# FFN1 of a streaming-encoder layer: the down-projection over pairs of groups in seven chained products, the weight sums by accumulating DMAs

### What is the reference?

```python
def swiglu_ffn(h, w_up, w_down):            # D_MODEL 1024, D_FF 2816, all float32
    a, b = jnp.split(h @ w_up, 2, axis=-1)
    return (jax.nn.silu(a) * b) @ w_down

x = x + 0.5 * swiglu_ffn(rms_norm(x, ffn1_norm), ffn1_w_up, ffn1_w_down)   # FFN1: the change is here
h = rms_norm(x, mix_norm)
proj = h @ w_in                              # convolution, chunked attention, memory attention, gates
...
x = x + y @ w_out
x = x + 0.5 * swiglu_ffn(rms_norm(x, ffn2_norm), ffn2_w_up, ffn2_w_down)
return rms_norm(x, final_norm)
```

### What does the change do?

Three things are changed, all of them in FFN1.

The down-projection takes two groups at a time. The 2 x 2 blocks (hidden tiles of group 2k or 2k+1, output columns in two halves, frames in two halves) go through seven products (a Winograd form), each with 4 column tiles of 128; VectorE makes the seven forms of the hidden values (`d_raw`), ScalarE and GpSimd cut them. The products are chained: a product is added by TensorE on top of the sum that is already in its banks, and after each one VectorE takes the running sum, times 0.5 or -0.5, into x. The last group goes down directly as before.

The up-projection keeps seven products for gate and value, in a chained form as well: four products run in one pair of banks, two in another, one alone; copies and additions per group fall from 8 + 16 to 8 + 6.

The weights come in phases of four units of 128 x 1024 (up, up, pair; fifteen phases), cut in whole units with four slots. Three of the four sums of a phase are made by an accumulating DMA that GpSimd starts, from DRAM onto the raw unit; VectorE makes the fourth. The low parts of the weights move from GpSimd to VectorE. The turning of the memory tokens and the storing of the bias rows are spread over later groups.

```diff
+BLOCKS = ((0, 0), (1, 0), (0, 1), (1, 1))
+UPS = 7
+PLAIN_UP = {0: (0, 0), 2: (0, 1), 6: (1, 1)}
+SUMMED = {1: (1, 0), 3: (1, 0), 4: (0, 0), 5: (1, 0)}
+BY_DMA = {1: (1, 1), 4: (1, 0), 3: (0, 0)}
+FIRST_CHAIN, SECOND_CHAIN = (0, 3, 4, 6), (1, 5)
+CHAIN_START = (0, 1, 2)
+PAIR_ORDER = (0, 1, 3, 5, 4, 2, 6)
+for _k in range(COUPLES):
+    PHASES += [("up", 2 * _k + 1), ("up", 2 * _k + 2), ("pair", _k)]
...
+            def add_block(n, j):                       # GpSimd
+                f = f_unit(n, SUMMED[j])
+                if j == 1:
+                    f_raw_wait(pool, f)
+                else:
+                    pool.wait_ge(f_lo_done, cut_of(n, {4: 0, 3: 1}[j]) + 1)
+                nc.gpsimd.dma_start(f_raw(f), a["weights"][f_unit(n, BY_DMA[j])],
+                                    accum_op=ALU.add).then_inc(sum_landed[j], 16)
...
+            def pair_down(k, i):                       # TensorE
+                j, p, g = PAIR_ORDER[i], cut_pair(k, i), 2 * k + 2
+                pe.wait_ge(f_lo_done, p + 1)
+                pe.wait_ge(d_lo_done, UPS * k + i + 1)
+                first = 0 if j in FIRST_CHAIN else 4
+                for e in range(2):
+                    if i >= 2:
+                        pe.wait_ge(acc_done, EVICTIONS * k + 2 * (i - 2) + e + 1)
...
+                    for d in (2 * e, 2 * e + 1):
+                        for t in range(2):
+                            at_col = t * PIECE + d * P
+                            mm = step(bank(first + d)[:, 0:HN],
+                                      both(f_hi, f_lo, ALL, f_slot(p), slice(at_col, at_col + P)),
+                                      both(d_hi, d_lo, ALL, j, t), j in CHAIN_START and t == 0, t == 1,
+                                      j not in CHAIN_START)
+                    mm.then_inc(f_used, 1)
...
+            def round_cuts(n):                         # ScalarE: high parts
+                for p in range(cuts_made[0], min(n, len(CUTS))):
+                    whole_wait(act, p)
+                    if p >= CUT:
+                        act.wait_ge(f_used, cut_used(p - CUT))
+                    copy(f_hi[:, f_slot(p), :], whole_cut(p), f_hi_done)
...
+            def low_cuts(n):                           # VectorE: low parts, and the fourth sum
+                for p in range(lows_made[0], min(n, len(CUTS))):
+                    dve.wait_ge(f_hi_done, p + 1)
+                    nc.vector.tensor_tensor(f_lo[:, f_slot(p), :], whole_cut(p), f_hi[:, f_slot(p), :].bitcast(F32),
+                                            ALU.subtract).then_inc(f_lo_done, 1)
+                    phase, j = CUTS[p]
+                    if phase != "down" and j == 3:
+                        add_last_block(phase, p)
...
+            def take_pair(k, i, e):                    # VectorE: 128x640 from PSUM into x
+                j, n = PAIR_ORDER[i], EVICTIONS * k + 2 * i + e
+                t, r, sign = EVICTED[j]
+                dve.wait_ge(f_used, 2 * cut_pair(k, i) + e + 1)
...
+                nc.vector.scalar_tensor_tensor(out=to, in0=halves((0 if j in FIRST_CHAIN else 4) + 2 * e), scalar=sign,
+                                               in1=to, op0=ALU.mult, op1=ALU.add).then_inc(acc_done, 1)
...
             for kind, g, i in STEPS[:-KT]:             # VectorE's order
+                now, then = cuts_ahead(kind, g, i)
+                low_cuts(now)
                 if kind == "up":
...
+                    if i in ADDED:
+                        add_results(g, i)
+                    if i >= UPS - 2:
+                        for part in range(2):
+                            scale_result(g, part, i - (UPS - 2))
...
                 else:
+                    for e in range(2):
+                        take_pair(g, i, e)
+                    if g < COUPLES - 1 and i in (1, 2):
+                        (first_forms, first_difference)[i - 1](g + 1)
...
+                low_cuts(then)
```

More of the change, by code:

```diff
@@ L92 @@
 F_RAW = 6
-F_CUT = 6
 PIECE = UNIT // 2
[L95 to L113, removed]
+BLOCKS = ((0, 0), (1, 0), (0, 1), (1, 1))
[5 more added lines that the diff above has]
+CHAIN_START = (0, 1, 2)
+COPIED = {0: (0, 0, 1.0), 1: (1, 1, -1.0), 3: (0, 1, 1.0), 6: (1, 0, -1.0)}
@@ new lines @@
+COPIES = 2 * len(COPIED)
+ADDED = {2: (0, 0, ALU.add), 4: (1, 1, ALU.subtract), 5: (0, 1, ALU.add)}
+ADDS = 2 * len(ADDED)
+PAIR_ORDER = (0, 1, 3, 5, 4, 2, 6)
+EVICTED = {0: (0, 0, 0.5), 1: (1, 1, -0.5), 3: (0, 1, 0.5), 5: (0, 1, 0.5), 4: (1, 1, -0.5), 2: (0, 0, 0.5),
+           6: (1, 0, -0.5)}
+EVICTIONS = 2 * UPS
+COUPLES = GROUPS // 2
+X00, X01, N1, X10, X11, N2, T3, T4 = range(1, 9)
+FORM_OF = {0: X00, 1: N1, 2: X10, 3: N2, 4: T3, 5: X11, 6: T4}
+ROWS = 7
+ROW_PLAIN = {0: (0, 0), 2: (1, 0), 5: (1, 1)}
@@ L117, with order_of @@
+ROW_SUMS = (1, 3, 4, 6)
+LAST_PAIR = (2, 3, 0, 1, 2, 3, 0, 1)
 DIRECT = ((0, 0), (0, 1), (1, 0), (1, 1), (2, 0), (2, 1), (3, 0), (3, 1))
+PHASES = []
+for _k in range(COUPLES):
+    PHASES += [("up", 2 * _k + 1), ("up", 2 * _k + 2), ("pair", _k)]
 STEPS = []
-for _g in range(1, GROUPS):
-    STEPS += [("up", _g, j) for j in range(UPS)] + [("down", _g - 1, d) for d in range(KT)]
+for _kind, _g in PHASES:
+    STEPS += [(_kind, _g, i) for i in range(UPS)]
 STEPS += [("down", GROUPS - 1, d) for d in range(KT)]
-ALL_PIECES = [(kind, g, 2 * (i // 4) + h if kind == "down" else i) for kind, g, i in STEPS
-              if kind == "up" or i % 4 == 0 for h in range(2 if kind == "down" else 1)]
+def order_of(kind):
+    return PAIR_ORDER if kind == "pair" else tuple(range(UPS))
@@ L126 @@
+CUTS = [(n, j) for n, (kind, _) in enumerate(PHASES) for j in order_of(kind)] + [("down", c) for c in range(2)]
+LAST_ACC = EVICTIONS * COUPLES
 WARM_UP = 12
-SUM_AHEAD = 4
-ROWS_AT = ((0, 0), (5, 0), (0, 1), (5, 1), (2, 0), (2, 1), (1, 0), (1, 1), (3, 0), (3, 1), (4, 0), (4, 1), (6, 0), (6, 1))
-TWO_ROWS = [m for m, chunk in ROWS_AT if len(ROW_SUMS[m]) > 1 and chunk == 0]
+ROWS_AT = ((0, 0), (1, 0), (0, 1), (1, 1), (2, 0), (2, 1), (3, 0), (3, 1), (4, 0), (4, 1), (5, 0), (5, 1), (6, 0), (6, 1))
@@ L141 @@
 N_PAR = C_LNB + CT
-MEM_AT = tuple(range(2, 2 + KT))
+MEM_GROUP = GROUPS - KT
 MEM_ITEMS = MH // 2
@@ L181, in down_unit, with up_phase, pair_phase, cut_of @@
     return base + (6 * g + 8 + c if g < GROUPS - 1 else 6 * g + 4 + c)
[L184 to L191, removed]
-def f_slot(p):
[L196 to L211, removed]
+def up_phase(g):
+    return (g - 1) // 2 * 3 + (g - 1) % 2
+def pair_phase(k):
+    return 3 * k + 2
+def cut_of(n, j):
+    return UPS * n + order_of(PHASES[n][0]).index(j)
+def cut_up(g, j):
+    return cut_of(up_phase(g), j)
+def cut_pair(k, i):
+    return UPS * pair_phase(k) + i
+def cut_down(c):
+    return UPS * len(PHASES) + c
+def f_unit(n, block):
+    return 4 + 4 * n + BLOCKS.index(block)
+def f_down(c):
+    return 4 + 4 * len(PHASES) + c
+def f_slot(p):
+    return (p - len(CUTS)) % CUT
+def cuts_ahead(kind, g, i):
+    if kind == "down":
+        p = cut_down(i // 4)
+        return p + CUT, p + CUT
+    n = up_phase(g) if kind == "up" else pair_phase(g)
+    p = UPS * n + i
+    late = [q for q in range(p, min(p + CUT, len(CUTS))) if CUTS[q][1] == 3 and
+            q >= p + (2 if PHASES[CUTS[q][0]][0] == "pair" else 3)]
+    if not late:
+        return p + CUT, p + CUT
+    q = late[0]
+    now = q == p + (2 if PHASES[CUTS[q][0]][0] == "pair" else 3)
+    return q, q + 1 if now else q
+def part_bank(g, j):
+    if j in SECOND_CHAIN:
+        return 2
+    return 4 if (j in FIRST_CHAIN) == (g % 2 == 1) else 6
+def copy_index(g, j, part):
+    return COPIES * (g - 1) + 2 * sum(i in COPIED for i in range(j)) + part
+def add_index(g, j, part):
+    return ADDS * (g - 1) + 2 * sum(i in ADDED for i in range(j)) + part
 def lo_on_vector(u):
@@ L364, in program, with hid_part, again, inside @@
         ct_hi, ct_lo = into("ct_hi", [P, CT, P], F32R), into("ct_lo", [P, CT, P], F32R)
[L367 to L378, removed]
+        hid_region = region(size([P, 2, HN]) + 2 * size([P, UPS, 2, HN]))
+        hid_at = at[0] - size([P, 2, HN]) - 2 * size([P, UPS, 2, HN])
+        into = hid_region()
+        x01 = into("x01", [P, 2, HN])
+        d_lo, d_hi = into("d_lo", [P, UPS, 2, HN], F32R), into("d_hi", [P, UPS, 2, HN], F32R)
+        into = hid_region()
+        into("beside_raw", [P, 2, HN])
+        d_raw = into("d_raw", [P, UPS, 2, HN])
+        def hid_part(n):
+            def again():
+                here = [hid_at + n * size([P, KT // 2, LOC])]
+                def inside(name, shape, dt=F32):
+                    t = place(name, shape, dt, here[0])
+                    here[0] += size(shape)
+                    return t
+                return inside
+            return again
+        hid_regions = [hid_part(0), hid_part(1)]
+        into = hid_part(3)()
+        mv = (mv_0, into("mv_1", [P, BANK]))
+        lcol, xcol = into("lcol", [P, 5]), into("xcol", [P, 2, 5])
```

(231 more changed lines are left out.)

341 lines of the change are left out of this document (139 added, 202 removed).

### What does the profiler show before the change?

One profiled execution on the slowest core, in us unless ns is written; L12 is line 12 of the kernel. 1 busy time (PEld: TensorE's weight loads), 2 busy tenths in 40 slices (PEclk: granted clock), 3 DMA queues, 4 the chain that ended last, 5 costly groups with the idle time before them and its releaser, 6 DMA issues.

```text
span 750.6 us, 11959 instructions; the slowest of 8 cores (748.4 to 750.6 us)
## 1 busy us (share of the span) xinstructions
PE 740.9 (99%) x4462; PEld 676.2 (90%) x4462; DVE 637.4 (85%) x881; ACT 401.1 (53%) x635; POOL 306.1 (41%) x212
## 2 busy tenths in 40 slices
PE   8999999999999999999999999999999999999996
PEld 6789999999999999999999998989888776678885
DVE  4999889998989898979797778889849879799996
ACT  3554463444343435353535345572357886788885
POOL 0167887868686868685959620000000000000000
PEclk9999999999999999999999999999999999999999
DMA  9347250504040413132221467696109999999992
GB/s 251 118 134 201 87 154 16 165 5 143 27 140 29 125 45 113 57 100 70 69 101 44 153 200 216 188 301 215 57 18 287 321 321 322 326 331 318 321 326 100
DMA packets 41842, 122.31 MB, mean 163 GB/s; under 512 B 3896, under 2 KB 4024, under 8 KB 41528
## 3 DMA queue, kind: packets, MB, share of 16 engines
q1 hardware_dynamic: 38448, 111.95, 46.7%
q10 hardware_dynamic: 3336, 9.59, 4.5%
HBM read 121.00 MB, written 3.15 MB: 165 GB/s over the span
## 4 chain that ended last, share of the span: by engine, by line
PE 92%; DVE 3%; DMA 2%; issue 1%; ACT 1%; SPq 0%; DVEq 0%; ACTq 0%
PE ps L671 27%; PE ps L673 26%; PE ps L672 26%; PE ps L870 2%; PE ps L727 2%; PE ps L739 2%; DMA w_raw<-weights 2%; DVE w_lo L516 1%; PE ps L1126 1%; PE ps L942 1%; ACT w_hi L1196 1%; PE ps L1010 1%; PE ps L1035 1%; PE ps L1072 0%; DVE sums_b L1668 0%
## 5 line engine op out<-in xcount | busy, mean ns | idle before, releaser
L671 PE MATMUL ps<-s_hi,f_hi 128*128 128x320 f32 x560 | 173.3, 309 | 0.0
L672 PE MATMUL ps<-s_lo,f_hi 128*128 128x320 f32 x560 | 173.0, 309 | 0.0
L673 PE MATMUL ps<-s_hi,f_lo 128*128 128x320 f32 x560 | 173.0, 309 | 0.0
L572 POOL TENSOR_TENSOR f_lo<-w_raw,f_hi 128x512 fp32r<-128x512 f32 x84 | 123.9, 1488 | 18.5 <-ACT f_hi L1205 18.4
L671 PE MATMUL ps<-hid_hi,f_hi 128*128 128x320 f32 x352 | 109.6, 311 | 0.2 <-DVE up_value L1701 0.2
L673 PE MATMUL ps<-hid_hi,f_lo 128*128 128x320 f32 x352 | 108.7, 309 | 0.0
L672 PE MATMUL ps<-hid_lo,f_hi 128*128 128x320 f32 x352 | 108.7, 309 | 0.0
L671 PEld LDWEIGHTS ps<-s_hi,f_hi 128*128 128x128 f32 x560 | 105.1, 188 | 0.1
L672 PEld LDWEIGHTS ps<-s_lo,f_hi 128*128 128x128 f32 x560 | 105.1, 188 | 0.1
L673 PEld LDWEIGHTS ps<-s_hi,f_lo 128*128 128x128 f32 x560 | 105.1, 188 | 0.0
L1205 ACT ACTIVATE f_hi<-w_raw 128x512 fp32r<-128x512 f32 x84 | 52.8, 630 | 84.0 <-PE ps L673 84.0
(11 more groups left out here) (233 smaller groups left out, 1465.0 us busy)
## 6 DMA issues: line engine op xcount, KB each, us to landing
w_raw<-weights SPq DMA_DIRECT2D x152, 512.0 KB, 7.9
w_wide<-weights SPq DMA_DIRECT2D x54, 512.0 KB, 12.2
x<-x_in SPq DMA_DIRECT2D x8, 320.0 KB, 9.2
bias_rows<-rel_ext ACTq DMA_DIRECT2D x1, 2560.0 KB
bias<-bias_rows ACTq DMA_DIRECT2D x8, 320.0 KB, 7.6
gates<-b_gate ACTq DMA_DIRECT2D x1, 1536.0 KB, 11.1
w_raw<-weights SPq DMA_DIRECT2D x4, 256.0 KB, 8.8
mem_tok<-mem_in ACTq DMA_DIRECT2D x1, 1024.0 KB, 8.1
```

The lines of the kernel that those rows point to most:

```text
L572: nc.gpsimd.tensor_tensor(f_lo[:, f_slot(p), :], whole_piece(p)[0], f_hi[:, f_slot(p), :].bitcast(F32), ALU.subtract).then_inc(f_lo_done, 1)
L671: nc.tensor.matmul(dst, sh, mh, start=start, stop=False)
L672: nc.tensor.matmul(dst, sh, ml, start=False, stop=False)
L673: return nc.tensor.matmul(dst, sl, mh, start=False, stop=stop)
```

### How long did it take before?

| | |
|---|---|
| measured, median of 2 | 753.86 us (752.48 to 755.24) |
| the profiled execution | 752.34 us, span 750.6 us on its slowest core |
| spans of the 8 cores | 748.4 to 750.6 us, granted TensorE clock 0.998 to 0.999 |
| TensorE busy | 740.9 us (99%), 4462 matmuls |
| VectorE, ScalarE, GpSimd busy | 637.4 us (85%), 401.1 us (53%), 306.1 us (41%) |
| first up-projection by products begins | 45.7 us |
| last down-projection matmuls of FFN1 | about 449 us |
| DMA in all | 122.31 MB, 163 GB/s |

### What did the forecast say?

TensorE was taken to bound the kernel from 46.06 to 451.00 us. From 753.9 us, 17.5 for removed matmuls was subtracted and 6 for idle TensorE added: about 742 us, range 735 to 757.

### Faster or slower?

Change in run time: +4.0%.

The changed kernel is slower: the ratio to the kernel before is 1.0395, 95% interval 1.0333 to 1.0456. Its undisturbed executions lie at 778.7 to 779.9 us, those of the kernel before at 752.3 to 755.2 us (medians 779.5 and 752.5 us, a ratio of 1.036). The execution profiled took 778.93 us, its slowest core 777.1 us.

A forecast was written before the change was run, and what follows sets the result against it.

The forecast's parts named there:

- What the removed matmuls are worth: Down-projection of ten groups: 960 matmuls become 840, so 120 leave TensorE's path at 0.146 us each, saving 17.5 us.
- What VectorE gives back: Pair phases: VectorE, taking GpSimd's low parts at 1.22 us, leaves TensorE idle 5 to 9 us over five; 6 us added.
- the up phases have room: Up-projection phases: VectorE's work fits beside TensorE's there, so no lost time was added for them.
- The eviction chain: Pair phases: chained products wait for VectorE's evictions two steps back, behind low parts; 5 to 9 us idle over five.
- The accumulating DMAs: Weight sums: 45 more transfers of 512 KB, each sum having about 8 us in a pair phase; no time added.
- the likeliest case: Weight sums by accumulating DMA: they land in time, so they get no term in the forecast.
- the way to a slower kernel that was named: Accumulating DMAs land in 12 us or more, 15 phases lose 3 us each: 781 us; slower by over 2%: 0.10.

### Why was the prediction wrong?

The forecast was 742 us, in a range of 735 to 757, and the kernel took 779. Point by point:

- **What the removed matmuls are worth: right as a price, but the changed kernel didn't get it.** 120 matmuls at the pace of 0.146 us were put at 17.5 us. With GpSimd's subtractions narrowed to 20 of 320 columns, TensorE's busy time fell from 740.9 to 725.1 us, 15.8 us; in the changed kernel it fell by 4.8. The length of one matmul in the groups view, 309 ns, would have made it 37 us. The forecast wrote the count of the pairs with a factor of 2 too many; 7 x 4 x 2 x 3 = 168 for each of five pairs gives its 840, and 120 matmuls are indeed gone (4462 to 4342).
- **What VectorE gives back: rightly put on VectorE, wrong in the price and in the place, and this is the step that failed.** The forecast put 5 to 9 us of idle TensorE over five pairs. It priced VectorE's low part at 1.22 us, a row measured in a stage in which GpSimd does nothing, and never asked what GpSimd would still do in FFN1. It still makes 37 low parts of the hidden forms, 128x640, of 1.6 to 2.6 us each, several in a row just ahead of a pair. Beside them a VectorE operation that reads two operands from SBUF can last as much longer: a scaling of 0.82 us took 4.32 beside 3.32 us of subtractions. The trace of before had the warning. Its sums of 128x512 took 0.68 us at the least and 1.5 to 1.6 in the median (nanoseconds, minimum/median/maximum), beside a GpSimd that was busy for 296.06 of 404.94 us:

```profile
L1668 DVE TENSOR_TENSOR sums_a<-w_raw x50: 678/1525/1814, 31.7 to 400.9; 128x512 f32<-128x512 f32 x50
L1668 DVE TENSOR_TENSOR sums_b<-w_raw x50: 676/1594/1818, 40.7 to 407.2; 128x512 f32<-128x512 f32 x50
```

- **The main cause of the 26 us lost is this delay.** GpSimd's 73.8 us of subtractions add 44 us to VectorE's busy time (628.3 against 584.2 us with the subtractions narrowed). Cut down to 20 of 320 columns, with the rest of the low parts left out, they let the kernel run in 744 us, 0.9891 of the kernel before; moved to VectorE whole, with nothing left out, in 751 us, 1.0021 of it. The changed kernel is at 1.0395. So the best kernel here that leaves nothing out is no faster than the one before.
- **Where it is paid: not where the forecast looked.** It held that the up phases have room, which with the subtractions narrowed they have, and it had no term for the memory tokens. But in the changed kernel the long operations, such as the scaling of 4.32 us, stand at the end of the up phase ahead of a pair, and TensorE waited 22.3 us in four waits at the start of a pair, for VectorE's cut of the memory tokens, which stands behind those scalings. After these four gaps the granted clock was 0.51 or 0.52 for 3.1 to 6.1 us; with a fifth such stretch in the first pair, 93 matmuls ran in the time of 159, some 9.6 us. In all, TensorE's busy time is 11.0 us above that with the subtractions narrowed (736.1 against 725.1). Moving the cut of the tokens ahead of the scalings, alone, gave 766 to 768 us: the lateness came back as waits for low parts and for ScalarE's copies. With the subtractions narrowed, the same move changed nothing (744.0 to 744.5 us).
- **The eviction chain: right in size.** Stepping through a pair gave 5 to 9 us of idle TensorE over five pairs; with the subtractions narrowed it waited 5.8 us in nine waits for VectorE's evictions, and the kernel took 744 us, beside the 742 that were forecast; with them on VectorE it waited 7.1 us in fourteen. The forecast took half of VectorE's 0.477 us additions as gone; it is more, 16 a group became 6.
- **The accumulating DMAs: no cost to be seen, as the likeliest case had it, and the way to a slower kernel that was named was the wrong one.** Between 120 and 400 us they landed in 6.5 us in the median (12 were feared), none of TensorE's waits in the grouped products was for a DMA, and every faster kernel kept them all. The forecast gave 781 us for that way; that 779 us were measured is chance, since it came by another.

The Trainium skill, "SBUF — State Buffer", section "Who interferes with whom", says that VectorE and GpSimd share a pair of ports into SBUF under an exclusive lock, and that a VectorE instruction with two SBUF inputs contends with a GpSimd instruction that reads SBUF. The trace agrees: 3.50 us more beside 3.32 us of GpSimd, and none on VectorE's additions from PSUM (0.47 to 0.48 us throughout). By the same section it is the engine that issues second that waits. The starts of the records don't show who that is: the scaling's record starts 0.30 us before the subtractions' and it is the scaling that waits, while at 115.66 us a low part starts 0.24 us before a subtraction and it is GpSimd that takes longer. What decides between the two is not settled by these runs.

The Trainium skill, "TensorE: Matmul & The Clock Gate", section "What's actually happening", has the half clock as the state of an idle TensorE. The trace agrees: 0.51 was granted after 5.2 us without a matmul.

### What carries over to other kernels?

When work moves to VectorE, price it by rows from a stretch in which GpSimd does what it will do beside it, and read the minimum and the maximum of an operation, not its mean alone: a mean of 1.50 us hid most operations at 1.22 and a few above 3. What is left on GpSimd of elementwise work on SBUF is not free because GpSimd is 14% busy; it can cost VectorE its own length when it falls together with operations on two SBUF operands (here 44 us in all for 73.8 us of it), and it matters where TensorE waits next. A gap of TensorE is worth more than its length: here 5.2 us cost 2.3 more at half clock.

### What did the runs show of the hardware?

- Two GpSimd subtractions back to back (3.32 us) held up one and the same VectorE operation for 3.50 us; it did not get in between them. GpSimd was hardly slowed there: 1.66 us each, beside 1.58 at its fastest.
- At other places it is GpSimd that is slowed. Here its subtraction took 2.42 us and VectorE's two low parts kept their 1.22 and 1.21 us:

```profile
115.66 1.22 DVE L1819 TENSOR_TENSOR f_lo<-w_raw,f_hi 128x1024 fp32r<-128x1024 f32 x1
116.80 1.54 DVE L1985 SCALAR_TENSOR_TENSOR x<-ps,x 128x640 f32<-128x640 f32 x2
118.26 1.21 DVE L1819 TENSOR_TENSOR f_lo<-w_raw,f_hi 128x1024 fp32r<-128x1024 f32 x1
```

```profile
115.90 2.42 POOL L684 TENSOR_TENSOR d_lo<-d_raw,d_hi 128x640 fp32r<-128x640 f32 x1 [16.44 <-DVE d_raw L1891]
```

- VectorE's operations with an operand in PSUM are untouched: the evictions took 0.817 us in the mean, as before (0.815), and the additions 0.48 us.
- GpSimd's issue of an accumulating DMA of 512 KB took 0.95 us, and with the subtractions on VectorE, VectorE's low parts took 1.220 us in the mean beside 45 of them: the issues don't hold VectorE up.
